# First tokens and key weights in four blocks, the first low-rank product among the first keys, and new orders of the first pairs and of the last rows

### What is the reference?

```python
hn = rmsnorm(h, norm_mix_g)
q, k, v, r, a_low = jnp.split(hn @ w_in, ...)          # 512, 512, 1024, 1024, 16 columns
log_a = jax.nn.log_sigmoid(a_low @ w_a2 + b_a) / 16    # the decays: the low-rank product is a_low
lc = jnp.cumsum(chunks(log_a), axis=2)
lend = lc[:, :, -1:]
d_state = jnp.einsum('bcshd,bcshv->bchdv', k * jnp.exp(lend - lc), v)
state = exp(lend) * state + d_state                    # scanned over the chunks
...
h = h + (rmsnorm(o) * silu(r)) @ w_out
h = h + swiglu_ffn(rmsnorm(h, norm_ffn_g), w_gu, w_down)
return rmsnorm(h, final_norm_g)                        # the last rows
```

### Which lines change?

Pair 0's tokens come in four blocks of two 128-row parts, each followed by its block of key weights; the weights of the gate and the gate bias come later in the queue, and the tokens of pair 1 ahead of the bias. TensorE goes block by block: two parts of the low-rank product, high and low, and the first of two key products. The lists of ScalarE and VectorE follow that order. Pairs 0 and 1 have their keys and decays in another order, pair 3's squares, variances and roots are made ahead of pair 2's decays, and of pair 2's second tile six key products rather than four stand ahead of its decay. In the final norm VectorE adds the second part ahead of the first tile's root, and ScalarE makes its guess of the root from the sum of squares itself, not from the variance that VectorE makes of it. A wait and a semaphore count follow the blocks.

```diff
@@ -290,6 +291,10 @@
+        def turned_parts(p, n):
+            return n + 1 if p == 0 else KD // 2 + NT * (p - 1) + n + 1
         def tok(t):
@@ -323,12 +328,6 @@
                     sp.wait_ge(k_done, 2 * (p - 1))
-                if p == 0:
-                    for part, loaded in ((slice(0, KD // 2), xT_first), (slice(KD // 2, KD), xT_loaded[0])):
-                        sp.dma_start(xT_raw_of(p)[:, part, :], xT[0, :, part, :]).then_inc(loaded, 16)
-                        if loaded is xT_first:
-                            sp.dma_start(first_in[:, :], first_small).then_inc(first_loaded, 16)
-                    return
                 sp.dma_start(xT_raw_of(p)[:, :, :], xT[p]).then_inc(xT_loaded[p % 2], 16)
@@ -345,14 +344,16 @@
-            load_xT(0)
-            load_keys(0)
-            sp.dma_start(wa2_raw[:, :], w_a2).then_inc(wa2_loaded, 16)
-            load_keys(2)
-            load_keys(4)
-            load_keys(6)
+            for b in range(KD // 2):
+                two = slice(2 * b, 2 * b + 2)
+                sp.dma_start(xT_first_raw[:, two, :], xT[0, :, two, :]).then_inc(xT_block[b], 16)
+                if b == 0:
+                    sp.dma_start(first_in[:, :], first_small).then_inc(first_loaded, 16)
+                load_keys(2 * b)
+                if b == 2:
+                    sp.dma_start(wa2_raw[:, :], w_a2).then_inc(wa2_loaded, 16)
+            load_xT(1)
             sp.dma_start(b_gate[:, :], gate_bias).then_inc(bias_loaded, 16)
-            load_xT(1)
             sp.dma_start(const_in[:, :], const_small).then_inc(const_loaded, 16)
@@ -397,13 +398,10 @@
-                if p == 0:
-                    pe.wait_ge(wa_ready, 2)
-                else:
-                    pe.wait_ge(aT_done, p)
+                pe.wait_ge(aT_done, p)
                 for k in range(KD):
                     if k % 4 == 0:
-                        pe.wait_ge(xT_hi_done, 2 * p + k // 4 + 1)
+                        pe.wait_ge(xT_hi_done, turned_parts(p, k // 4))
                     pe.matmul(ps[0:6 * RANK, BANK_A, 0:OWN], wa_for_hi[:, k, :], xT_hi[p % 2][:, k, :], start=k == 0,
@@ -418,6 +416,18 @@
                 low_rank_low(p)
+            def first_low_rank(b):
+                pe.wait_ge(wa_ready, 2)
+                pe.wait_ge(xT_hi_done, b + 1)
+                for k in (2 * b, 2 * b + 1):
+                    pe.matmul(ps[0:6 * RANK, BANK_A, 0:OWN], wa_for_hi[:, k, :], xT_hi[0][:, k, :], start=k == 0, stop=False)
+                pe.wait_ge(xT_lo_done, b + 1)
+                for k in (2 * b, 2 * b + 1):
+                    ins = pe.matmul(ps[0:6 * RANK, BANK_A, 0:OWN], wa_for_lo[:, k, :], xT_lo[0][:, k, :], start=False,
+                                    stop=k == KD - 1)
+                if b == KD // 2 - 1:
+                    ins.then_inc(a_done, 1)
@@ -515,24 +525,23 @@
                 pe.matmul(ps[:, BANKS_G[1], :], ones[:, 0:P], ones, start=True, stop=True)
-            low_rank(0)
-            for k in range(KD):
-                first_keys(k)
-                if k == 2:
+            for b in range(KD // 2):
+                first_low_rank(b)
+                first_keys(2 * b)
+                if b == 3:
+                    first_sums()
                     gates(0)
-                if k == 3:
-                    first_sums()
+                first_keys(2 * b + 1)
             low_rank(1)
...
             gates(1)
+            keys(1, 0, 4)
             decays(0, 0)
-            keys(1, 0, 4)
+            keys(1, 1, 0, 4)
             decays_passed(0, 0)
             decays(0, 1)
-            keys(1, 1, 0, 4)
+            keys(1, 1, 4)
             decays_passed(0, 1)
-            keys(1, 1, 4)
             for c in range(3):
@@ -552,9 +561,10 @@
                     low_rank(p + 1)
-                keys(p, 1, 0, 4)
+                part = 6 if p == 2 else 4
+                keys(p, 1, 0, part)
                 decays(p, 1)
-                keys(p, 1, 4)
+                keys(p, 1, part)
                 gates(p + 1)
@@ -762,11 +772,12 @@
                     act.wait_ge(k_done, 2 * (p - 1))
-                k = slice(4 * n, 4 * n + 4)
-                if p == 0 and n == 0:
-                    act.wait_ge(xT_first, 16)
+                if p == 0:
+                    act.wait_ge(xT_block[n], 16)
+                    k = slice(2 * n, 2 * n + 2)
                 else:
-                    act.wait_ge(xT_loaded[p % 2], 16 * (p // 2 + 1))
+                    act.wait_ge(xT_loaded[p % 2], 16 * ((p + 1) // 2))
+                    k = slice(4 * n, 4 * n + 4)
                 hi(xT_hi[p % 2][:, k, :], xT_raw_of(p)[:, k, :]).then_inc(xT_hi_done, 1)
@@ -870,18 +881,17 @@
             act.preload_act_table_set("natural_log_exp_and_others")
-            turned_hi(0, 0)
-            turned_hi(0, 1)
-            act.wait_ge(first_loaded, 16)
-            first_squares(0)
-            first_weights_hi(0, 2)
+            for b in range(KD // 2):
+                turned_hi(0, b)
+                if b == 0:
+                    act.wait_ge(first_loaded, 16)
+                first_weights_hi(2 * b, 2 * b + 2)
+                if b % 2 == 1:
+                    first_squares(b // 2)
+            turned_hi(1, 0)
             rank_hi(0)
-            first_weights_hi(2, 3)
-            first_squares(1)
-            first_weights_hi(3, KD)
-            turned_hi(1, 0)
+            turned_hi(1, 1)
             guess_root(0)
-            turned_hi(1, 1)
             soft_log(0, 0)
@@ -920,16 +930,21 @@
             gates_hi(2)
+            squares(3, [0])
             row_hi(2, 0)
+            squares(3, [1])
+            guess_root(3)
             for p in range(2, PAIRS):
...
                 row_hi(p, 1)
-                squares(p + 1, [0])
+                if p > 2:
+                    squares(p + 1, [0])
                 rank_hi(p + 1)
...
                 decay(p, 1)
-                squares(p + 1, [1])
-                guess_root(p + 1)
+                if p > 2:
+                    squares(p + 1, [1])
+                    guess_root(p + 1)
                 rows_hi(p, 1)
@@ -1079,9 +1094,12 @@
-            def f_guess_root(t):
-                act.wait_ge(f_variance_done, t + 1)
-                act.activation(f_rstd[:, t:t + 1], f_variance[:, t:t + 1], ACT.Ln).then_inc(f_log, 1)
+            def f_guess_root(t, n, base):
+                act.wait_ge(f_based, t + 1)
+                act.wait_ge(f_squared, NT + n + 1)
+                act.activation(f_rstd[:, t:t + 1], f_sumsq[:, NT + n:NT + n + 1], ACT.Ln, scale=1 / D, bias=base)\
+                    .then_inc(f_log, 1)
                 act.wait_ge(f_log, t + 1)
@@ -1091,8 +1109,10 @@
                 f_square(NT + n, t, last_cols(cols))
-                if n != 1:
-                    f_guess_root(t)
+                if n == 0:
+                    f_guess_root(0, n, f_base[:, 0:1])
+                elif n == 2:
+                    f_guess_root(1, n, f_base[:, NT:NT + 1])
             act.wait_ge(f_rstd_ready, 2)
@@ -1288,35 +1308,31 @@
             weights_of_a()
-            for part in range(4):
-                turned_lo(0, part)
-            first_weights_lo(0, 2)
-            rank_lo(0)
-            first_weights_lo(2, 3)
             mid = slice(2 * RANK, 4 * RANK)
+            for b in range(KD // 2):
+                turned_lo(0, b)
+                first_weights_lo(2 * b, 2 * b + 2)
+                if b == 2:
+                    dve.wait_ge(xT_squared, 1)
+                    add_squares(0, 2)
             dve.wait_ge(wa2_loaded, 16)
...
                 .then_inc(wa2_ready, 1)
-            first_weights_lo(3, 4)
-            for n in range(2):
-                dve.wait_ge(xT_squared, n + 1)
-                add_squares(4 * n, 4 * n + 2)
+            dve.wait_ge(xT_squared, 2)
+            add_squares(4, 6)
             dve.wait_ge(squares_added, 2)
             add_squares(0, 4)
-            first_weights_lo(4, 6)
+            rank_lo(0)
+            turned_lo(1, 0)
+            turned_lo(1, 1)
             variances(0)
-            first_weights_lo(6, 7)
             roots(0)
...
             gates_in(0, 1)
-            first_weights_lo(7, KD)
-            turned_lo(1, 0)
-            gates_min(0, 0)
-            turned_lo(1, 1)
             turned_lo(1, 2)
             turned_lo(1, 3)
+            gates_min(0, 0)
             gates_of(0, 0)
@@ -1329,11 +1345,11 @@
             rows_lo(0, 0)
+            turned_lo(2, 0)
             decayed_keys(0, 1)
             gates_min(1, 0)
-            turned_lo(2, 0)
+            rows_lo(0, 1)
             turned_lo(2, 1)
-            rows_lo(0, 1)
             gates_min(1, 1)
@@ -1348,13 +1364,13 @@
             decayed_keys(1, 1)
+            roots(2)
             add_outer(0, 3)
             total(1, 1)
-            roots(2)
             add_outer(0, 4)
             gates_in(2, 0)
+            add_outer(0, 5)
             gates_in(2, 1)
-            add_outer(0, 5)
```

(43 more changed lines are left out.)

### What does the profiler show before the change?

How to read it: one execution, slowest core, us unless ns; L and a number is a source line. 1 busy time by engine, 2 the same in 40 slices (tenths; PEclk the granted TensorE clock), 3 DMA queues, 4 the chain that set the end, 5 groups by cost and what they waited for, 6 DMA issues and landing times.

```text
span 511.9 us, 6400 instructions; the slowest of 8 cores (509.9 to 511.9 us)
## 1 busy us (share of the span) xinstructions
PE 499.8 (98%) x2376; PEld 414.4 (81%) x2376; DVE 338.3 (66%) x566; ACT 284.9 (56%) x470; POOL 22.8 (4%) x24
## 2 busy tenths in 40 slices
PE   8999989999999999999999999999999999999994
PEld 7787868888888888888888878888888888888884
DVE  3988878686968584674543685858556666554644
ACT  4787764646464762344445665755556556454642
POOL 1011110101010100000000000000000000000001
PEclk9999999999999999999999999999999999999999
DMA  8975013131133102264353467675666666777762
GB/s 240 330 238 166 0 55 110 44 122 42 42 131 96 31 22 61 50 160 115 107 145 84 124 171 221 177 192 184 186 183 187 185 186 181 183 190 192 195 150 83
DMA packets 32927, 71.16 MB, mean 139 GB/s; under 512 B 3488, under 2 KB 3744, under 8 KB 32000
## 3 DMA queue, kind: packets, MB, share of 16 engines
q1 hardware_dynamic: 32752, 70.48, 48.5%
q10 hardware_dynamic: 144, 0.26, 0.1%
HBM read 69.68 MB, written 1.05 MB: 138 GB/s over the span
## 4 chain that ended last, share of the span: by engine, by line
PE 87%; DVE 4%; DMA 3%; ACT 2%; issue 1%; SPq 1%; DVEq 0%; ACTq 0%
PE ps L585 16%; PE ps L586 16%; PE ps L589 16%; PE ps L394 10%; PE ps L396 10%; PE ps L395 10%; DMA xT_raw<-xT 3%; PE ps L414 1%; PE ps L719 1%; PE ps L407 1%; DVE xT_lo L1132 1%; DMA ring_raw<-w_out 1%; PE ps L477 1%; PE ps L476 1%; PE ps L606 1%
## 5 line engine op out<-in xcount | busy, mean ns | idle before, releaser
L1275 DVE SCALAR_TENSOR_TENSOR ring_lo<-ring_raw,first_in,ring_hi 128x512 fp32r<-128x512 f32 x144 | 100.9, 747 | 27.4 <-ACT ring_hi L863 26.6
L863 ACT ACTIVATE ring_hi<-ring_raw,first_in 128x512 fp32r<-128x512 f32 x144 | 96.0, 717 | 38.6 <-DMA ring_raw<-w_gu 11.7
L585 PE MATMUL ps<-ring_hi,hT_hi 128*128 128x512 f32 x176 | 69.6, 396 | 0.0
L586 PE MATMUL ps<-ring_hi,hT_lo 128*128 128x512 f32 x176 | 68.6, 390 | 0.0
L589 PE MATMUL ps<-ring_lo,hT_hi 128*128 128x512 f32 x176 | 54.3, 390 | 0.0
L394 PE MATMUL ps<-key_hi,x_hi 128*128 128x512 f32 x112 | 45.0, 402 | 1.8 <-issue 1.1
L1132 DVE TENSOR_TENSOR ring_lo<-ring_raw,ring_hi 128x512 fp32r<-128x512 f32 x44 | 29.7, 690 | 22.1 <-ACT ring_hi L759 21.8
L396 PE MATMUL ps<-wk_hi,xT_lo 128*128 128x512 f32 x112 | 43.8, 391 | 0.0
L394 PE MATMUL ps<-wk_hi,xT_hi 128*128 128x512 f32 x112 | 43.8, 391 | 0.0
L396 PE MATMUL ps<-key_hi,x_lo 128*128 128x512 f32 x112 | 43.8, 391 | 0.0
L395 PE MATMUL ps<-wk_lo,xT_hi 128*128 128x512 f32 x112 | 43.8, 391 | 0.0
(11 more groups left out here) (205 smaller groups left out, 922.2 us busy)
## 6 DMA issues: line engine op xcount, KB each, us to landing
ring_raw<-w_gu SPq DMA_DIRECT2D x88, 256.0 KB, 3.3
ring_raw<-w_down SPq DMA_DIRECT2D x44, 256.0 KB, 3.7
x_stage<-x SPq DMA_DIRECT2D x8, 1024.0 KB, 11.2
ring_raw<-w_vr SPq DMA_DIRECT2D x32, 256.0 KB, 2.8
xT_raw<-xT SPq DMA_DIRECT2D x7, 1024.0 KB, 7.0
ring_raw<-w_out SPq DMA_DIRECT2D x16, 256.0 KB, 3.2
wk_raw<-w_qk SPq DMA_DIRECT2D x4, 512.0 KB, 10.2
ring_raw<-w_qk SPq DMA_DIRECT2D x8, 256.0 KB, 3.1
```

The costliest lines, as they stand in the source:

```text
L585: pe.matmul(ps[:, banks[t], :], l_hi[:, k, tok(t)], w_hi, start=first, stop=False)
L586: pe.matmul(ps[:, banks[t], :], l_lo[:, k, tok(t)], w_hi, start=False, stop=False)
L863: act.activation(ring_hi[slot][:, :], ring_raw[slot][:, :], ACT.Copy, scale=by)\
L1275: dve.scalar_tensor_tensor(out=ring_lo[slot][:, :], in0=ring_raw[slot][:, :], scalar=by, in1=ring_hi[slot][:, :].bitcast(F32), op0=ALU.mul ...
```

### What were the times without the change?

| | |
|---|---|
| time, median of 3 runs | 514.57 us (513.91 to 514.84) |
| profiled execution, its own time | 513.76 us |
| span of its slowest core | 511.9 us (eight cores: 509.9 to 511.9) |
| TensorE matmul (PE) busy | 499.8 us, 98% of the span |
| VectorE (DVE) busy | 338.3 us, 66% |
| ScalarE (ACT) busy | 284.9 us, 56% |
| mean granted TensorE clock, eight cores | 0.995 to 0.998 |
| transfers | 71.16 MB, mean 139 GB/s; 246 GB/s in the first 45 us |

### Did it help?

The kernel now needs 0.75% more time.

| | before | after |
|---|---|---|
| time, median of 6 runs each | 514.14 us (513.49 to 514.84) | 517.88 us (516.58 to 519.03) |
| ratio | | 1.0075, 95% interval 1.0062 to 1.0087 |
| profiled execution, its own time | 513.76 us | 518.53 us |
| spans of the eight cores | 509.9 to 511.9 us | 512.2 to 516.6 us |
| mean granted TensorE clock | 0.995 to 0.998 | 0.986 to 0.998 |

What follows compares the result with a forecast made beforehand. The prediction took TensorE, 98% busy, to bound the kernel. It summed 1.1 (first outer product) + 0.6 (pairs 2 and 3) + 0.9 (final norm) = 2.6 us, from 514.57 to 512.0 us, range 510.7 to 513.5.

Steps and rivals of the forecast that it cites:

- TensorE bounds the kernel and every microsecond reaches the end.: Whole kernel: TensorE is 98% busy, waiting only in the first 80 us, so each microsecond of earlier start reaches the end.
- The change moves a xT_lo behind the last x_lo, and that is worth 1.1 us at the first outer product.: First outer product: one of two xT_lo, some 1.2 us, moves behind the last x_lo; 1.1 us of TensorE's wait goes.
- VectorE has as much to do as before, so the front gains 0 to 0.5 us.: Front: pair 1's low parts on VectorE gate its low-rank product about as before, so 0 to 0.5 us is gained.
- My strongest way to the other side: Front: bunched VectorE work delays first sums and pair 1's low-rank product 1.5 us each; 515.6 us; chance of slower 0.05.
- Pairs 2 and 3 give 0.6 us.: Pairs 2 and 3: waits for xT_lo and GT, 0.5 us each, stand behind work moved to idle time; 0.6 us gained.
- The final norm gives 0.9 us.: End: ScalarE's logarithm begins right after the last sum of squares; up to 1.1 us go, 0.9 after VectorE's remaining work.

### Why was the prediction wrong?

The forecast was a gain of 2.6 us, to 512.0 us; the kernel became 3.7 us slower (517.88 against 514.14 us, ratio 1.0075). The main cause is that two parts of the change make TensorE's operands come later, and that the idle stretches which this opens also lower its clock. The change without these two parts took 511.81 us; with the decays of pair 0 moved behind more key products alone it took 515.00 us, with the block-wise front alone 515.82 us, and with both 517.88 us. The other parts gained the 2.3 us by which 511.81 lies under its kernel before, 514.09 us, and the two lost 6.1 us together; alone they lose 3.2 and 4.0 us, so 1.1 us of it overlaps. That 511.81 us lies near the forecast of 512.0 us is luck as to the terms: they were 1.1, 0.6 and 0.9 us, and in the median core the kernel without the two parts won 0.6 us, lost 0.4 us of it again, and won 0.8 and 0.54 us; the rest is that its slowest core lies closer to the others.

**"TensorE bounds the kernel and every microsecond reaches the end."** Right, and in both directions: from pair 4's low-rank product, which begins between 88 and 97 us, to TensorE's end the median core took 413.4 us in the kernel before, in the changed one and in all six others, so what was won or lost ahead of it stayed.

**"The change moves a xT_lo behind the last x_lo, and that is worth 1.1 us at the first outer product."** This step failed. The wait was listed with "issue" and no name, and I took x_lo for what ended it; for the kernel before that was right, as x_lo was ready at 41.99 us and the low part of the keys, on GpSimd, at 40.31 us. What the sum left out is the keys' own chain: decay on TensorE, exponential on ScalarE, product with the key on VectorE, high part, low part on GpSimd. The same change puts four more key parts, twelve matmuls of 0.23 us or 2.75 us, ahead of each of pair 0's decays. The decay of the second tile went out at 34.4 us before (median of the cores), at 37.2 us with this order and the old front, and at 38.7 us in the changed kernel. In core 0, which stayed at full clock, it went out at 38.14 us and the first outer product followed 5.75 us after it, at 43.89 us instead of 42.09 us. The wait there grew from 1.1 to 1.9 us, and GpSimd's low part of the keys ended it, at 43.83 us, while x_lo was ready at 42.71 us. With TensorE's old order and the old front the moved xT_lo did bring a gain, but a small one: the wait was gone and the first outer product came 0.6 us sooner behind pair 1's low-rank product (the wait had been 1.1 us in one core, the slowest, and 0.4 us in five of eight), and 0.4 us of that was lost again ahead of pair 2's low-rank product, where TensorE now stood up to 0.3 us for VectorE's copy of the first outer products.

**"VectorE has as much to do as before, so the front gains 0 to 0.5 us."** The premise was right (VectorE busy 339.1 against 338.3 us), the conclusion wrong: what counts is when it comes to what. Before, the low-rank product of pair 0 ran whole and early, the sums of squares were made among the key weights, and pair 0's gates were begun at 22.33 us; TensorE had the first sums at 18.33 us. In blocks, the low-rank product ends only with the last block, VectorE adds most of the squares behind all key weights (20.82 to 22.2 us), the first sums come at 22.29 us and the gates at 25.50 us. Pair 1's last low parts are ready at 28.1 us, not 27.1 us. TensorE's key products ran without a break from 9.3 us in core 0, but that bought nothing: it then waited 1.07 us for the squares, reached pair 1's low-rank product at 25.15 us against 25.02 us, and waited 0.84 us more within it, for pair 1's low parts. This order also hangs the squares on a transfer: ScalarE stood idle for 1.38 us before the last block of key weights in core 0 and began on it at 17.57 us, and in core 6, where TensorE waited 1.67 us at the sums, it was 2.08 us and 18.84 us; in core 0 of the kernel before, ScalarE waited for no key weights behind 13 us. Which part of the front costs most, the order of the transfers, TensorE's blocks or the lists of ScalarE and VectorE, was not taken apart and stays open. My strongest way to the other side named this bunching, but I gave it 5 in 100, and its 1.5 us at the first sums was about what some cores showed (1.67 us). Its other 1.5 us, at pair 1's low-rank product, was 0.84 us, and that its sum of 515.6 us is near the 515.82 us of the front alone is luck. Putting the first sums 0.92 us later in TensorE's list, with the old order of decays, moved the time by 0.3 us only, from 515.82 to 515.53 us (0.1 us against the kernel before of each): the wait moved behind.

**The clock.** No term of the sum had it. Where TensorE stood idle for 1.0 to 1.9 us, ahead of the first sums and of the first outer product of the changed kernel, the granted clock of some cores fell from 1.0 to 0.5 for several microseconds, and as the time is that of the slowest of eight cores, one such core is enough: the slowest core had a mean clock of 0.986 to 0.992 in every run. With 13 matmuls whose results are thrown away in those two places no core of the profiled run was under 0.996 and the time was 516.43 us, 1.45 us less. With the old front and eight such matmuls it was 514.25 instead of 515.00 us. So 1.45 of the 6.1 us is the least that the clock cost, as the added matmuls cost something themselves on cores whose wait was short. The profiled run, which took 518.53 us, gives an estimate for one core: its slowest, core 6, ended 4.4 us behind core 0, which stayed at full clock. Of that, 1.6 us had arisen by the first sums; from there to pair 1's low-rank product core 6 took 5.00 us against 2.86 us, from there to the second tile's decay 12.50 against 12.99 us, and from the first outer product to pair 2's low-rank product 6.30 against 5.26 us, which makes 2.7 us for the two falls. How much it is over all runs, between these two figures or beyond, stays open. By either figure the waits themselves and what they push back are the larger part.

**"Pairs 2 and 3 give 0.6 us."** Right in kind, by another account: the kernel without the two harmful parts took 0.8 us less from pair 3's low-rank product to TensorE's end. The wait for xT_lo, from which part of the gain was to come, went up from 0.5 to 0.9 us, as the last of pair 3's low parts still stands behind the row of totals; the waits for gate_lo (0.2 us) and GT (0.5 us) behind it are gone, and a new one of 0.3 us for GT stands in pair 2. The listed waits from pair 3's to pair 4's low-rank product fell from 1.2 to 0.9 us only, but from three to one, and each stop costs more than its row says: at the 1.93 us ahead of the first outer product of the changed kernel the matmuls before and behind it started 2.32 us apart instead of 0.23 us, and the next one 0.35 us later instead of 0.23 us, 2.2 us in all. With some 0.27 us more for each stop the two stops less make the 0.8 us; that is an estimate.

**"The final norm gives 0.9 us."** Right in kind, mis-sized: 0.54 us. The logarithm begins 1.0 us sooner after its sum of squares, but the first tile's root and row product now stand behind the second part's addition, so the last addition on VectorE begins 0.24 us after TensorE's end (505.83 against 505.59 us), where it was 0.03 us, and the variance, which VectorE now makes behind a row product, ends at 507.50 us, so that the root begins 0.2 us behind its guess instead of 0.04 us. That variance took 0.61 us instead of 0.16 us, until 507.50 us, beside a GpSimd product that ended at 507.48 us.

### What carries over to other kernels?

When an order of matmuls is changed, write down for each product that moves later what is made from it, and follow that chain to the matmul that needs it: here 2.75 us of key products ahead of a decay cost 3.2 us by themselves, more than the 2.1 us of waits that were to be closed. Feeding an engine sooner is worth nothing if the engine behind it then gets its short, early tasks (sums, roots, gates) later; look at when each first result leaves, not at how much work there is. In a kernel that holds TensorE's clock up everywhere, keep new idle stretches of it short, and read the clock of every core, since one core that falls sets the time of all.

### What did the runs show of the hardware?

Idle stretches of TensorE of 0.9 to 1.9 us were followed by a granted clock of 0.5 on some cores and not on others, with the same program and the same wait: behind 1.93 us four cores of eight fell in one run of the old front with later decays, and four did not. The shortest was 0.89 us, in one core of the kernel with later sums. Matmuls of 512 columns then started 0.43 us apart instead of 0.23 us. In the kernel before, whose profiled run had waits of 0.4 to 1.1 us at the first outer product, no core had a mean under 0.995 in 33 runs. The Trainium skill (TensorE: Matmul & The Clock Gate, "What's actually happening") names two states of this clock, 1.2 and 2.4 GHz, and the trace agrees: stretches of 3 us inside a fall read 0.50, and stretches outside one 1.00.

GpSimd and VectorE held each other up on the path of the keys. In the changed kernel GpSimd's key_lo took 1.85 us from 41.98 us while VectorE's x_lo ran until 42.71 us, where the other key_lo took 1.30 us; and VectorE's next xT_lo took 1.75 us from 42.63 us, until 44.38 us, where one alone takes 0.68 us. 42.71 us and 1.30 us make 44.01 us, near the 43.83 us at which key_lo ended, and 43.83 us and 0.68 us make 44.5 us. The Trainium skill (SBUF — State Buffer, "SBUF: two separate sides") says that VectorE, with two operands in SBUF, and GpSimd lock a shared pair of ports for a whole instruction, so that the other stands still until it ends; these two rows agree with that. The final norm has the same pattern: in core 0 of the kernel before VectorE's f_base took 0.67 us until 506.65 us and GpSimd's last product ran until 506.64 us, and in the changed kernel f_variance took 0.61 us until 507.50 us and that product ran until 507.48 us, where each takes 0.16 us or less alone. No run here took the overlap away, so what it costs the wait of 1.93 us, up to 0.55 us by the two durations of key_lo, is argued and not shown.
